# Reordering the first pair of each way down in a two-layer trunk: tile before weight item, PSUM reads before an item, M7 before S11

**Profile.** The page is one execution under the profiler, slowest core; times in us unless marked ns, Lnnn a source line. Parts: engine busy times, 40 slices in busy tenths (PEclk is TensorE's granted clock), DMA queues, the critical chain, the costliest instruction groups (busy, mean ns, idle before and its releaser), DMA issues.

```text
span 958.9 us, 15487 instructions; the slowest of 8 cores (957.5 to 958.9 us)
## 1 busy us (share of the span) xinstructions
PE 940.6 (98%) x6001; PEld 890.8 (93%) x6001; DVE 710.6 (74%) x1229; ACT 506.0 (53%) x919; POOL 15.9 (2%) x33
## 2 busy tenths in 40 slices
PE   9999999999999999999999999999999999999997
PEld 7899999999999899999999899989988899978886
DVE  5875676666789886896769766888853266689895
ACT  5612334344468632783357533774433455589985
POOL 0100000010000000000000000000000010000000
PEclk9999999999999999999999999999999999999999
DMA  8521111152122322222113211222264154199994
GB/s 261 178 67 44 53 59 63 49 160 83 67 65 69 102 75 67 89 89 89 67 66 105 94 67 62 86 94 89 66 208 139 61 172 172 51 323 312 334 331 160
DMA packets 32520, 114.77 MB, mean 120 GB/s; under 512 B 3920, under 2 KB 5072, under 8 KB 32320
## 3 DMA queue, kind: packets, MB, share of 16 engines
q1 hardware_dynamic: 29808, 103.30, 32.1%
q0 software_dynamic: 2496, 10.47, 3.5%
q10 hardware_dynamic: 144, 0.02, 0.0%
HBM read 113.25 MB, written 0.52 MB: 119 GB/s over the span
## 4 chain that ended last, share of the span: by engine, by line
PE 90%; DVE 4%; ACT 3%; issue 2%; DMA 1%; SPq 0%; DVEq 0%; ACTq 0%
PE PS L595 21%; PE PS L757 20%; PE PS L582 18%; PE PS L789 17%; PE PS L935 5%; PE PS L587 2%; DVE X L1976 1%; DVE W_lo L1862 1%; DVE raw L1851 1%; PE PS L1005 1%; PE PS L992 1%; DMA X<-x_in 1%; PE PS L637 1%; PE PS L977 1%; ACT W_hi L1129 1%
## 5 line engine op out<-in xcount | busy, mean ns | idle before, releaser
L789 PE MATMUL PS<-A_hi,W_hi 128*128 128x320 f32 x384 | 119.0, 310 | 3.1 <-DVE A_lo L1941 3.1
L789 PE MATMUL PS<-A_hi,W_lo 128*128 128x320 f32 x384 | 118.7, 309 | 0.0
L789 PE MATMUL PS<-A_lo,W_hi 128*128 128x320 f32 x384 | 118.4, 308 | 0.0
L1862 DVE TENSOR_TENSOR W_lo<-raw,W_hi 128x512 fp32r<-128x512 f32 (+1 forms) x160 | 85.1, 554 | 17.2 <-ACT W_hi L1129 10.3
L1976 DVE TENSOR_TENSOR X<-X,PS 128x320 f32<-128x320 f32 x128 | 60.5, 484 | 35.0 <-PE PS L789 33.8
L1146 ACT CAST W_hi<-raw 128x1024 fp32r<-128x1024 f32 x51 | 53.3, 1048 | 60.8 <-PE PS L582 29.8
L1584 DVE TENSOR_TENSOR W_lo<-raw,W_hi 128x1024 fp32r<-128x1024 f32 x51 | 62.2, 1220 | 27.5 <-ACT W_hi L1146 26.9
L757 PE MATMUL PS<-G_lo,W_hi 128*128 128x320 f32 x256 | 79.0, 309 | 0.0
L757 PE MATMUL PS<-G_hi,W_hi 128*128 128x320 f32 x256 | 79.0, 309 | 0.0
L757 PE MATMUL PS<-G_hi,W_lo 128*128 128x320 f32 x256 | 78.9, 308 | 0.0
L789 PEld LDWEIGHTS PS<-A_hi,W_hi 128*128 128x128 f32 x384 | 72.1, 188 | 4.0 <-DVE A_lo L1941 3.9
(11 more groups left out here) (334 smaller groups left out, 2476.4 us busy)
## 6 DMA issues: line engine op xcount, KB each, us to landing
raw<-weights SPq DMA_DIRECT2D x129, 512.0 KB, 3.3
X<-weights SPq DMA_DIRECT2D x24, 512.0 KB, 11.4
in_g<-weights SPq DMA_DIRECT2D x16, 512.0 KB, 11.1
spare<-weights SPq DMA_DIRECT2D x9, 512.0 KB, 11.2
M<-weights SPq DMA_DIRECT2D x9, 512.0 KB, 11.2
M<-bias_in POOLq DMA_DIRECT2D x13, 320.0 KB, 9.2
X<-x_in SPq DMA_DIRECT2D x8, 320.0 KB, 9.6
X<-x_in POOLq DMA_DIRECT2D x8, 320.0 KB, 8.6
```

The costliest lines, as they stand in the source:

```text
L789: last = pe.matmul(down_ps(i, bank), down_w(fb, i, name, w)[:, P * m:P * (m + 1)], b, start=start and m == 0 and p == 0, stop=(m == len(ti ...
L1862: last = dve.tensor_tensor(lo, of(name), hi, ALU.subtract)
```

**Starting point.**

- median of 3 runs: 961.04 us
- span of the profiled execution, slowest core: 958.9 us (all cores 957.5 to 958.9)
- TensorE (PE) busy: 940.6 us, 98%
- VectorE (DVE) busy: 710.6 us, 74%
- ScalarE (ACT) busy: 506.0 us, 53%
- chain that ended last: PE 90%, DVE 4%, ACT 3%, issue 2%, DMA 1%
- matmuls on the way down (L789), one of 320 columns: 309 ns long, starts 0.147 us apart
- low part of a hidden tile (L1941), one of 24: 819 ns
- clock granted to TensorE: 0.998 to 1.000 of full speed on each core

**Reference program.**

```python
def squared_relu_mlp(h, w1, w2):
    return jnp.square(jax.nn.relu(h @ w1)) @ w2     # 1024 -> 4096 -> 1024, float32

for layer in range(DEPTH):                          # DEPTH = 2
    h = rms_norm(x, mix_norm[layer])
    if layer % 2 == 0:
        x = x + retention_pool_mixer(h, ...)
    else:
        x = x + chunk_attention(h, ...)
    x = x + squared_relu_mlp(rms_norm(x, ffn_norm[layer]), w_ffn_in[layer], w_ffn_out[layer])
return rms_norm(x, final_norm)
```

**Modification.** In the first pair (`i == 0`) of each way down three orders change. VectorE makes the last hidden tile's low part ahead of item `x - 2` (M4's weights of this pair). VectorE makes item `x + 1` (M2 and M6 of the next pair) after the two reads of PSUM that wait for S11 and M7, not ahead of them. TensorE does M7 ahead of S11. The step numbers follow the new order, and with them the step after which a weight slot is free: for the item of M3 and M7 in a first pair it is now one step sooner. The work itself is unchanged.

```diff
-DOWN_LAST = tuple(DOWN.index(name) for name in ("M5", "M6", "M7", "S12", "M4", "S21"))
+DOWN_FIRST = ("M1", "M5", "M2", "M6", "M3", "M7", "S11", "S12", "M4", "S22", "S21")
+DOWN_LAST = ("M5", "M6", "M7", "S12", "M4", "S21")
...
-def down_step(fb, i, n):
-
-    return STEPS * fb + PRODUCTS + len(DOWN) * i + n
+def down_step(fb, i, name):
+
+    return STEPS * fb + PRODUCTS + len(DOWN) * i + (DOWN if i else DOWN_FIRST).index(name)
...
                     down(fb, i, "M3", 2, False, [hidden_right(2 * m + 1) for m in first_pairs])
-                    down(fb, i, "S11", 1, False, [hidden_left(k) for k in plain], plain_tile)
+                    if i:
+                        down(fb, i, "S11", 1, False, [hidden_left(k) for k in plain], plain_tile)
                     pe.wait_ge(down_read, READS * pair + 3)
                     down(fb, i, "M7", 0, False, [hidden_sum(1, m) for m in first_pairs], sums(1))
+                    if i == 0:
+                        down(fb, i, "S11", 1, False, [hidden_left(k) for k in plain], plain_tile)
                     down(fb, i, "S12", 2, False, [hidden_right(k) for k in plain])
...
-                dve.wait_ge(up_done, down_step(fb, i, DOWN.index(done)) + 1)
+                dve.wait_ge(up_done, down_step(fb, i, done) + 1)
...
                     down_add(fb, i, 2, a, 1, 0, ALU.subtract, "M6")
                     if i == 0:
+                        tile_lo(fb, KT - 1)
                         split_item(x - 2)
-                        tile_lo(fb, KT - 1)
                         split_item(x - 1)
                     if x < ITEMS * FB:
                         split_item(x)
+                    if x < ITEMS * FB and i:
                         split_item(x + 1)
                     down_add(fb, i, 3, a, 0, 1, ALU.add, "S11")
                     down_add(fb, i, 4, b, 1, 0, ALU.add, "M7")
+                    if i == 0:
+                        split_item(x + 1)
```

**After the run.** Faster: a run takes 0.69% less time than it did.

The changed kernel took 954.0 us (median of 5 runs, 953.77 to 954.17); the kernel before, on the same chip, took 960.61 us (median of 5). The ratio is 0.9931, with a 95% interval of 0.9918 to 0.9943: 6.6 us faster, which is well within 2%. One of the five runs of the kernel before was a slow one, of 989.7 us, and the ratio is taken without it.

The account below looks back on a forecast made before the run. TensorE was taken to bound the kernel, busy for 98% of the span. Gains in blocks 0 to 3 of 1.3 + 1.9 + 1.9 + 1.3 = 6.4 us gave 954.7 us, range 953.0 to 958.0.

Parts of the forecast that it names:

- Tile first, and M7 ahead of S11, end the tile wait: First pair, blocks 1 to 3: TensorE's 1.0 us wait for the last tile's low part goes, 1.2 us start to start.
- 1.9 us per block ahead of M4: First pair: M4 starts at 434.5 instead of 436.40 us, 1.9 us sooner per block, some 0.6 us of wait staying.
- 1.3 us in block 0: First pair of block 0: only the wait ahead of M4 exists and goes whole, about 1.3 us.
- 1.3 us in block 3: First pair of the last block: VectorE also prepares the next layer, has 1.27 us idle; 1.3 us instead of 1.9.
- The moved item costs nothing in the second pair: Deferred item x+1 is made by 435.5 us and wanted after 440, so it costs nothing there.
- Later stages move along: Stages behind the ways down: also bound by TensorE, transfers start when buffers come free, so they should move along.
- The other side: Second pairs: deferred item delays sum, high part and reads; new TensorE waits over 2 us each, about 963 us; no separate chance.

**Why the prediction was right, and where it was off.**

The forecast was 954.7 us, 6.4 us less than before; measured were 954.0 us and 6.6 us less.

**The main cause.** Each of the four blocks of the first MLP ends in a way down, four pairs of output tiles of eleven TensorE steps each, and the change gains its time at one of these steps, M4 of the first pair. M4 writes a PSUM bank that VectorE must have read, and VectorE works in order, so M4 starts when VectorE is through with all that stands ahead of its two reads. From the end of the last hidden tile's high part to the end of these reads VectorE needed 5.96 us before and 4.06 us after; M4 started 11.36 us into the way down of block 1 before and 9.47 us after, and that way down shortened by the same 1.90 us. With the move of the next pair's weight item behind the reads alone, the four ways down took 5.3 us less, of 6.7 us for the whole change. The Trainium skill, "TensorE: Matmul & The Clock Gate", section "Architectural detail: the array is 16× 32×32, not 1× 128×128", calls VectorE and ScalarE strict first-in first-out; the trace agrees: before, VectorE stood idle for 1.50 us, until 430.74, in front of a weight item, although the tile behind it, begun only at 431.08 us, had its high part ready at 430.39.

**Tile first, and M7 ahead of S11, end the tile wait.** The forecast was that TensorE's wait of 1.0 us for the last tile, in three of the four blocks, vanishes, and it did. But the reason given, that M7 ahead of S11 makes room, is of no use to the time: with TensorE's old order and the rest of the change a tile wait of 0.37 us came back, the 0.50 us wait ahead of M4 went, and the ways down took 215.1 us in sum against 215.2. What the tile's place gives is 0.31 us per block at M4: VectorE begins with the tile 5.38 us into the way down, instead of standing until 5.70 us for a weight item's high part. Without it the four ways down took 0.93 us more. Waits of one engine in a row do not add: with the tile first and M7 ahead, but the weight item left ahead of the reads, the tile wait of 1.03 us reappeared as a longer wait ahead of M4 (1.11 became 2.07 us), and M4 started only 0.32 us sooner.

**1.9 us per block ahead of M4.** Forecast were 1.9 us in blocks 1 and 2, with a wait of 0.6 us left ahead of M4; measured were 1.90 and 1.89 us, with 0.50 us left.

**1.3 us in block 0.** Measured were 1.34 us. Of the two waits that the change aims at, only the one ahead of M4 exists there, and it went whole.

**1.3 us in block 3.** The forecast let VectorE's 1.27 us of idle time cap the gain in the last block. This term was too small: measured were 1.57 us. M4 gained 1.9 us there too, and it was the second pair that gave back 0.34 us, not 0.6: counted from M6 of that pair, M3, M7 and M4 started 0.18, 0.29 and 0.34 us later than before. VectorE, which prepares the next layer there, had no idle time over 0.15 us from 639.79 to 649.2 us on core 0; that its reads are what TensorE met is inferred from this and from the order of the code, since no wait there is long enough for a bracket. Of the 0.7 us between 954.7 and 954.0 us this term is some 0.3, and 0.4 us is the starting point, 961.04 us against 960.61 in the runs beside the change.

**The moved item costs nothing in the second pair.** That holds in blocks 0 to 2, but by a margin that the forecast did not know. With the next pair's first item moved behind the reads too, blocks 1 and 2 gained 0.66 us more each and blocks 0 and 3 lost 1.8 and 0.8 us. VectorE then stood 0.48 us in each block for a high part that ScalarE could only make later, and in block 0 also 1.32 us ahead of its reads. In blocks 0 and 3, where it has further work to do (scalings of `X`, and the next layer's tiles), it ran out of slack in the second pair, and TensorE waited 1.1 us there.

**Later stages move along.** From the last way down to the last matmul took 262.30 us before and 262.23 after, so the stages behind gave nothing back.

**The other side.** The forecast named as its strongest rival new waits of over 2 us in each second pair, since a deferred item delays its sum, ScalarE's next high part and VectorE's later reads. They did not come with the change: TensorE has no bracket in any second pair, and the one of 0.16 us in the third pair of block 3 was 0.13 to 0.16 us before. The rival's path is real all the same, as the 1.1 us with one more item deferred show.

**What to carry to other kernels.**

Where two waits of the bottleneck engine end on the same helper engine, add up that helper's in-order work to the last of them: an earlier wait taken away alone moves into the later one. Put reads that free a buffer ahead of work that is wanted later, but no further than the point where the helper would itself stand waiting for the results it reads, and ask who waits for what the delayed work makes. And look for the block with the least slack, since it decides how far work can be put off.

**What the runs showed of the hardware.**

A single wait of 2.07 us can cost more than itself. With the tile first and M7 ahead, but the weight item left ahead of the reads, TensorE was busy without a break at a granted clock of 1.00 (2.4 GHz), then waited 2.07 us ahead of M4, and around its restart (from 0.1 us before it to 1.4 us after it, by core and block) the clock fell to half (1.2 GHz, matmuls 0.266 us apart instead of 0.147) for about 3.4 us; the way down took 56.5 us where the same order without the fall took 55.0. It followed 23 of 24 such waits of 2.07 to 2.09 us on cores 0 to 3. No shorter wait in the ways down of these cores, up to 1.22 us, had a fall behind it: before the change there were waits of 1.03 and 1.11 us, 3.3 us of work apart, and the clock stayed at 1.00. The Trainium skill, "TensorE: Matmul & The Clock Gate", section "What's actually happening", has a clock gate that follows how busy TensorE has been of late, with these two levels in its table; by that rule the trace agrees, with 0.50 in the stretch behind the wait. Why one wait in 24 had no fall was not tried.
